# One-hot rows for dense expert gates: one comparison per four tokens, or two per token

## The chip, the cores and the metric

The kernel runs on one core of a Trainium2 chip. The metric is device time in microseconds (us) of one launch; the median of three runs of the kernel before is 4379.02 us (4378.94 to 4389.61). The engines are TensorE (PE in the profile; its weight loads are PEld), VectorE (DVE), ScalarE (ACT), GpSimd (POOL) and SyncE (SP, which issues the transfers).

## The reference, cut to what matters

Two sequences of 256 tokens go through two layers of an encoder. Each layer ends in a feed-forward part with 16384 experts (128 x 128 pairs of sub-keys). For each token, 8 heads choose 16 experts each; the gates are a softmax over each head's 16.

```python
s1, i1 = lax.top_k(sc[:, :, 0], PEER_TOPK)
s2, i2 = lax.top_k(sc[:, :, 1], PEER_TOPK)
cand_s = (s1[..., :, None] + s2[..., None, :]).reshape(t, PEER_HEADS, PEER_TOPK * PEER_TOPK)
cand_i = (i1[..., :, None] * PEER_NKEYS + i2[..., None, :]).reshape(t, PEER_HEADS, PEER_TOPK * PEER_TOPK)
top_s, top_pos = lax.top_k(cand_s, PEER_TOPK)
eidx = jnp.take_along_axis(cand_i, top_pos, axis=-1)
gate = jax.nn.softmax(top_s, axis=-1)
...
u = peer_u[eb]
a = jax.nn.gelu(jnp.einsum('thkd,td->thk', u, xb).astype(jnp.float32))
wgt = (a * gb).astype(xb.dtype)
return jnp.einsum('thk,thkd->td', wgt, peer_v[eb])
```

## The kernel before, in words

The 512 tokens are four tiles of 128. For the last tile the kernel gathers the chosen experts' rows. For the first three (384 tokens, DTOK) it computes all 16384 experts densely and multiplies the activations by a dense gate that is zero where a token did not choose the expert. The stage named "gate" (line 2059 on) builds these dense gates: for each token a 128 x 128 matrix, entry (i, j) being the sum of the gates of those of its 128 slots whose two sub-keys are i and j.

That matrix is a product of two one-hot matrices over the token's 128 slots, which lie on the 128 partitions. `SL.idx[:, 0, t]` and `SL.idx[:, 1, t]` hold the two sub-keys of each slot of token t as floats, `SL.g[:, t]` its gate, and `res.iota` the numbers 0 to 127 in every partition. The first one-hot row of a slot is (iota == key 0), the second (iota == key 1) times the gate; TensorE multiplies the two 128 x 128 matrices (contraction over the slots) into a quarter of a PSUM bank.

Tokens are worked in groups of four (SUB), four groups to a batch (NR = 4 buffers and 4 banks), four batches to a half block of 64 tokens, six half blocks (96 groups) to a layer. The order, engine by engine:

- VectorE (line 2097): waits until TensorE has done with the group that used the buffer (`mm`), then makes both one-hot rows of four tokens by one comparison of broadcast operands, 128 x 1024 values, and raises `ok`. It runs in a loop over batches.
- GpSimd (line 2107) multiplies the second row by the gate for the even groups of a batch; ScalarE (line 2145) does so for the odd groups, one instruction per token with the gate as its scale. Both write a tile of their own (`gh`).
- TensorE (line 2121) waits for the gated row and for a free bank (`cp`) and does the four products. After every odd group it adds one step of a product of the next part's experts (line 2126, "early product"), whose weights SyncE loads for each half block (line 2181). At the start of each half block it waits for that load.
- ScalarE (line 2152) copies each bank into a block of 64 tokens in transposed order, applies the gelu to the early product at the end of a half block (line 2171), and at the beginning of one waits until the block's earlier store is out.
- SyncE stores each finished block of 4 MB (line 2196), then the early product (line 2189), then loads the early weights for the half block after the next. The last block stays in SBUF and is stored in the next stage.

A stage begins and ends with a barrier of all engines. The last instructions of the stage before are VectorE's (lines 2052 and 2053); the next stage ("exp", line 2216 on) is the dense and gathered expert computation. The two layers run the same code in a loop. For comparison, the prediction reads VectorE instructions elsewhere: line 1938 and 1939 (comparisons of 128 columns with constants, the second also multiplies), lines 1577 and 251 (multiplication by one scalar per partition, 256 and 1024 columns), line 2016 (comparisons of 2048 columns, each with a wait), lines 2498, 2524 and 2511 (two tensors; 2511 has a scalar per partition too).

Of the kernel before, what the change touches and what calls it, by code (L numbers as in the profile page):

```python
# [18 lines left out]
ALU = mybir.AluOpType  # L19
ACT = mybir.ActivationFunctionType  # L20
# [5 lines left out]
P = 128  # L26
# [22 lines left out]
DTOK = DENSE * P  # L49
# [2009 lines left out]
def gate_stage(nc, res, SL, last_block, U, V):  # L2059

    PS = res.PS
    SUB = 4
    NR = 4
    BATCH = SUB * NR
    NBLK = DTOK // BLK
    with Stage(nc, "gate") as st:
        oh = st.sb("one_hots", [P, NR, 2, SUB, P])
        gh = st.sb("gated_one_hots", [P, NR, SUB, P])  # L2070
        gb = [st.sb("block", [P, P, BLK]), last_block]
        ok = st.sem("one_hots_ready")
        gp = st.sem("gated_by_pool")
        ga = st.sem("gated_by_scalar")
        mm = st.sem("four_tokens_done")
        cp = st.sem("bank_free")
        so = [st.sem(f"block{i}_stored") for i in range(2)]
        ahead = st.sem("first_expert_tiles_loaded")
        pu = st.sb("early_u", [P, 2, KC, P])
        pa = st.sb("early_a", [P, 2, DTOK])  # L2080
        pu_in = [st.sem(f"early_u{i}_loaded") for i in range(2)]
        pm = st.sem("early_product_done")
        pg = st.sem("early_gelu_done")
        ps = st.sem("early_a_stored")
        PER = BLK // BATCH
        b = st.block()

        def first(it, q):
            return it * BATCH + q * SUB

        @b.vector
        def _(dve):
            with dve.Fori(0, DTOK // BATCH) as it:
                for q in range(NR):
                    dve.wait_ge(mm, it * NR + q + 1)
                    shape = [P, 2, SUB, P]
                    dve.tensor_tensor(oh[:, q], SL.idx[:, :, bass.ds(first(it, q), SUB)][:, :, :, None].broadcast_to(shape),  # L2097
                                      res.iota[:, None, None, :].broadcast_to(shape), ALU.is_equal).then_inc(ok, 1)

        @b.gpsimd  # L2100
        def _(pool):

            with pool.Fori(0, DTOK // BATCH) as it:
                for q in range(0, NR, 2):
                    g = SL.g[:, bass.ds(first(it, q), SUB)][:, :, None].broadcast_to([P, SUB, P])
                    pool.wait_ge(ok, it * NR + q + 1)
                    pool.tensor_tensor(gh[:, q], oh[:, q, 1], g, ALU.mult).then_inc(gp, 1)

        @b.tensor
        def _(pe):  # L2110
            pe.sem_inc(mm, NR)

            def batch(it, half, r):
                for q in range(NR):
                    if q % 2 == 0:
                        pe.wait_ge(gp, it * (NR // 2) + q // 2 + 1)
                    else:
                        pe.wait_ge(ga, it * (NR // 2) + q // 2 + 1)
                    pe.wait_ge(cp, it * NR + q + 1)
                    for k in range(SUB):  # L2120
                        i = pe.matmul(PS[:, q, k * P:(k + 1) * P], gh[:, q, k, :], oh[:, q, 0, k, :],  # L2121
                                      start=True, stop=True)
                    i.then_inc(mm, 1)
                    if q % 2 == 1:
                        k = (r * NR + q) // 2
                        i = pe.matmul(PS[:, 4 + half, 0:DTOK], pu[:, half, k, :], SL.xT[:, k, :],
                                      start=k == 0, stop=k == KC - 1)
                        if k == KC - 1:
                            i.then_inc(pm, 1)

            with pe.Fori(0, NBLK // 2) as pair:
                for half in range(2):
                    pe.wait_ge(pu_in[half], 16 * pair + 16)
                    for r in range(PER):
                        batch((pair * 2 + half) * PER + r, half, r)

        @b.scalar
        def _(act):
            act.sem_inc(cp, NR)

            def gate(it, q):

                act.wait_ge(ok, it * NR + q + 1)
                for k in range(SUB):
                    i = act.activation(gh[:, q, k, :], oh[:, q, 1, k, :], ACT.Copy,
                                       scale=SL.g[:, bass.ds(first(it, q) + k, 1)])
                i.then_inc(ga, 1)

            def take_out(half, it, r, parts):
                for q in parts:  # L2150
                    act.wait_ge(mm, it * NR + NR + q + 1)
                    act.copy(gb[half][:, :, bass.ds(r * BATCH + q * SUB, SUB)].rearrange("p i t -> p t i"),
                             PS[:, q, :].rearrange("p (t i) -> p t i", t=SUB)).then_inc(cp, 1)

            with act.Fori(0, NBLK // 2) as pair:
                for half in range(2):

                    first_it = (pair * 2 + half) * PER
                    gate(first_it, 1)
                    gate(first_it, 3)  # L2160
                    act.wait_ge(so[half], 16 * pair + 16)
                    take_out(half, first_it, 0, (0, 1))
                    with act.Fori(1, PER) as r:
                        it = first_it + r
                        gate(it, 1)
                        take_out(half, it - 1, r - 1, (2, 3))
                        gate(it, 3)
                        take_out(half, it, r, (0, 1))
                    take_out(half, first_it + PER - 1, PER - 1, (2, 3))
                    act.wait_ge(pm, pair * 2 + half + 1)  # L2170
                    act.activation(pa[:, half], PS[:, 4 + half, 0:DTOK], ACT.Gelu_apprx_tanh).then_inc(pg, 1)

        @b.sync
        def _(sp):
            for half in range(2):
                sp.sem_inc(so[half], 16)
                sp.dma_start(SL.ur[:, half], U[half]).then_inc(ahead, 16)
                sp.dma_start(SL.vr[:, half], V[half * P:(half + 1) * P, :]).then_inc(ahead, 16)

            def load(i, half):  # L2180
                sp.dma_start(pu[:, half], U[bass.ds(i * GROUP + EARLY_SEL * GROUP + GROUP - 1, 1)]
                             .rearrange("a p k e -> (a p) k e")).then_inc(pu_in[half], 16)

            load(0, 0)
            load(1, 1)

            def store_early(pair, half, more):
                sp.wait_ge(pg, pair * 2 + half + 1)
                sp.dma_start(res.early[bass.ds(pair * 2 + half + EARLY_SEL, 1)].rearrange("a p t -> (a p) t"),
                             pa[:, half]).then_inc(ps, 16)  # L2190
                if more:
                    load(pair * 2 + half + 2, half)

            def store(pair, half):
                sp.wait_ge(cp, NR + (pair * 2 + half + 1) * (BLK // SUB))
                sp.dma_start(res.gates[:, :, bass.ds((pair * 2 + half) * BLK, BLK)].rearrange("a b t -> b a t"),
                             gb[half][:]).then_inc(so[half], 16)

            with sp.Fori(0, NBLK // 2 - 1) as pair:
                for half in range(2):  # L2200
                    store(pair, half)
                    store_early(pair, half, True)
            store(NBLK // 2 - 1, 0)
            store_early(NBLK // 2 - 1, 0, False)
            store_early(NBLK // 2 - 1, 1, False)
            sp.wait_ge(ps, 16 * NBLK)
            sp.wait_ge(ahead, 64)
            sp.wait_ge(so[0], 16 * (NBLK // 2 + 1))
            sp.wait_ge(so[1], 16 * (NBLK // 2))
# [595 lines left out]
```

## Time and profile before

| | us |
|---|---|
| median of 3 runs | 4379.02 |
| profiled execution, first to last instruction | 4377.0 |
| PE busy | 3997.6 |
| PEld busy | 3424.6 |
| DVE busy | 3043.9 |
| ACT busy | 1512.5 |
| POOL busy | 1384.3 |
| line 2097 (one-hot comparison), 192 instructions | 294.4 |
| line 2145 (gating on ScalarE), 384 instructions | 121.4 |

The span of the profiled execution is its own time as the profile has it; what lies around the span (launch and end) is the difference to the runs, about 2 us. Busy times are sums over the whole span, so an engine's share says little of one stage. In the timeline a row is a run of instructions of one line: its start, its length to the end of the last, and how many; where several short instructions overlap, the length of the row is less than the sum of their durations, and the distance of two starts is what an instruction really costs.

### The profile page before, as it was taken

To read this page: it belongs to the slowest core of one execution; us is meant where nothing else is said; L and a number is where in the kernel's file an instruction comes from. 1 tells how busy PE (TensorE), PEld (TensorE's weight loads), DVE (VectorE), ACT (ScalarE), POOL (GpSimd) and SP (SyncE) were. 2 spreads that over 40 slices of the span, in tenths; PEclk is the share of its full clock that TensorE was granted. 3 is DMA by queue.
4 is the path that set the end of the run, shared out by engine and by line. 5 is a ranking of instruction groups with operands and counts; after the bars stand their busy time and mean duration, and the time that the engine had idled before them with its cause. 6 is when DMAs were issued, how large, how long until landed. Compare 5 with 4: busy or idle time off the path is not lost. (4 is left out here: it accounts for less than half of the span.)

```text
span 4377.0 us, 60302 instructions
## 1 busy us (share of the span) xinstructions
PE 3997.6 (91%) x20042; PEld 3424.6 (78%) x20042; DVE 3043.9 (70%) x5075; ACT 1512.5 (35%) x2288; POOL 1384.3 (32%) x952
## 2 busy tenths in 40 slices
PE   8958898997889999999998689989978999999998
PEld 6757787776678888889876587877766788888897
DVE  3378432598878888888733674335977788888887
ACT  2142322116833333333321523222168233333333
POOL 0044212064433333333201332121544333333332
PEclk9979999999999999999999799999999999999999
DMA  3200322223798888888632003222247988888886
GB/s 117 69 10 1 116 77 73 81 86 100 196 322 296 295 300 297 293 302 279 211 107 59 10 1 125 68 82 79 80 123 212 309 300 297 293 300 298 292 283 207
DMA packets 473558, 770.99 MB, mean 176 GB/s; under 512 B 242896, under 2 KB 293840, under 8 KB 473168
## 3 DMA queue, kind: packets, MB, share of 16 engines
q1 hardware_dynamic: 399696, 500.85, 35.1%
q0 software_dynamic: 73728, 268.47, 18.1%
q8 instruction: 70, 1.15, 0.1%
q14 instruction: 64, 0.52, 0.0%
HBM read 706.57 MB, written 62.65 MB: 176 GB/s over the span
## 5 line engine op out<-in xcount | busy, mean ns | idle before, releaser
L2398 POOL DMA_INDIRECT exp_u_gathered<-in_peer_u,row_experts x256 | 400.0, 1562 | 1174.1 <-DVE exp_row_a L2503 1083.3
L125 PE MATMUL banks<-exp_v_hi,exp_w_hi 128*128 128x512 f32 x1536 | 609.0, 397 | 42.9 <-DVE exp_w_lo L2537 42.9
L126 PE MATMUL banks<-exp_v_hi,exp_w_lo 128*128 128x512 f32 x1536 | 603.1, 393 | 0.0
L127 PE MATMUL banks<-exp_v_lo,exp_w_hi 128*128 128x512 f32 x1536 | 600.4, 391 | 0.0
L125 PE MATMUL banks<-act_hi,exp_uT_hi 128*128 128x384 f32 x1632 | 555.1, 340 | 13.2 <-DVE exp_uT_lo L2498 13.2
L127 PE MATMUL banks<-act_lo,exp_uT_hi 128*128 128x384 f32 x1632 | 554.3, 340 | 0.0
L126 PE MATMUL banks<-act_hi,exp_uT_lo 128*128 128x384 f32 x1632 | 554.1, 340 | 0.0
L2498 DVE TENSOR_TENSOR exp_uT_lo<-uT_raw,exp_uT_hi 128x1024 fp32r<-128x1024 f32 x208 | 254.7, 1225 | 250.6 <-ACT exp_uT_hi L2453 250.6
L2460 ACT CAST exp_v_hi<-v_raw 128x1024 fp32r<-128x1024 f32 x256 | 267.4, 1044 | 427.0 <-PE banks L127 412.3
L125 PEld LDWEIGHTS banks<-exp_v_hi,exp_w_hi 128*128 128x128 f32 x1536 | 289.9, 189 | 126.0 <-DVE exp_w_lo L2537 63.6
L127 PEld LDWEIGHTS banks<-exp_v_lo,exp_w_hi 128*128 128x128 f32 x1536 | 290.4, 189 | 62.7
L2511 DVE SCALAR_TENSOR_TENSOR residual<-v_gathered,exp_row_w,residual 128x1024 f32<-128x1024 f32 x256 | 328.3, 1282 | 15.6
L126 PEld LDWEIGHTS banks<-exp_v_hi,exp_w_lo 128*128 128x128 f32 x1536 | 290.2, 189 | 56.3
L2453 ACT CAST exp_uT_hi<-uT_raw 128x1024 fp32r<-128x1024 f32 x208 | 218.2, 1050 | 331.9 <-PE banks L127 319.8
L2524 DVE TENSOR_TENSOR exp_v_lo<-v_raw,exp_v_hi 128x1024 fp32r<-128x1024 f32 x256 | 312.0, 1219 | 14.9 <-ACT exp_v_hi L2460 14.3
L125 PEld LDWEIGHTS banks<-act_hi,exp_uT_hi 128*128 128x128 f32 x1632 | 307.7, 189 | 16.9 <-DVE exp_uT_lo L2498 14.5
L126 PEld LDWEIGHTS banks<-act_hi,exp_uT_lo 128*128 128x128 f32 x1632 | 307.7, 189 | 2.4
L2398 POOL DMA_INDIRECT v_gathered<-in_peer_v,row_experts x256 | 283.4, 1107 | 82.7 <-issue 77.4
L2097 DVE TENSOR_TENSOR gate_one_hots<-slot_keys,iota 128x1024 f32<-128x1024 f32 x192 | 294.4, 1601 | 20.9 <-PE banks L2121 18.0
L127 PEld LDWEIGHTS banks<-act_lo,exp_uT_hi 128*128 128x128 f32 x1632 | 307.6, 188 | 0.0
L2503 DVE CUSTOM_DVE_ANT_0 exp_u_gathered<-exp_u_gathered,rows 128x1024 f32<-128x1024 f32 x256 | 298.0, 1220 | 0.0
L2121 PEld LDWEIGHTS banks<-gate_one_hots,gate_gated_one_hots 128*128 128x128 f32 x1536 | 187.5, 196 | 114.0 <-issue 44.7
(373 smaller groups left out, 8017.5 us busy)
## 6 DMA issues: line engine op xcount, KB each, us to landing
v_raw<-in_peer_v SPq DMA_DIRECT2D x256, 512.0 KB, 5.4
uT_raw<-in_peer_uT SPq DMA_DIRECT2D x208, 512.0 KB, 5.0
exp_gates<-dense_gates SPq DMA_DIRECT2D x256, 192.0 KB, 5.0
win_project_raw<-in_w_in SPq DMA_DIRECT2D x32, 1024.0 KB, 5.5
dense_gates<-gate_block SPq DMA_DIRECT2D x6, 4096.0 KB, 20.8
sel_early_u<-in_peer_uT SPq DMA_DIRECT2D x40, 512.0 KB, 3.5
cross_raw<-in_w_xkv SPq DMA_DIRECT2D x16, 1024.0 KB, 5.0
wpq_project_raw<-in_peer_wq SPq DMA_DIRECT2D x16, 1024.0 KB, 5.1
```

Of the source, the lines that this page charges most:

```text
L125: pe.matmul(out, lhs[0], rhs[0], start=first, stop=False)
L126: pe.matmul(out, lhs[1], rhs[0], start=False, stop=False)
L127: return pe.matmul(out, lhs[0], rhs[1], start=False, stop=last)
L2097: dve.tensor_tensor(oh[:, q], SL.idx[:, :, bass.ds(first(it, q), SUB)][:, :, :, None].broadcast_to(shape), res.iota[:, None, None, :].broa ...
L2121: i = pe.matmul(PS[:, q, k * P:(k + 1) * P], gh[:, q, k, :], oh[:, q, 0, k, :], start=True, stop=True)
L2398: pool.indirect_dma_start(out, None, table, bass.IndirectOffsetOnAxis(SL.row_idx[:, slot:slot + 1], 0)).then_inc(done, 16)
L2453: act.copy(uh[:, slot], ur[:, slot]).then_inc(uho, 1)
L2460: act.copy(vh[:, e], vr[:, e % 2]).then_inc(vho, 1)
L2498: dve.tensor_tensor(ul[:, slot], ur[:, slot], uh[:, slot].bitcast(F32), ALU.subtract).then_inc(ulo, 1)
L2503: dve.tensor_tensor_reduce(out=gu[:, e], in0=gu[:, e], in1=SL.rows[:], scale=1.0, scalar=0.0, op0=ALU.mult, op1=ALU.add, accum_out=ra[:, e ...
L2511: dve.scalar_tensor_tensor(out=X[:, DENSE, :], in0=gv[:, e], scalar=rw[:, e:e + 1], in1=X[:, DENSE, :], op0=ALU.mult, op1=ALU.add).then_in ...
L2524: dve.tensor_tensor(vl[:, e], vr[:, e % 2], vh[:, e].bitcast(F32), ALU.subtract).then_inc(vlo, 1)
```

## The change

VectorE makes the one-hot rows token by token. Each is one instruction with 128 columns that compares iota with a scalar per partition (the slot's key); the second multiplies by another scalar per partition (the gate) in the same instruction. So there are eight instructions per group where there was one, written out for all 96 groups instead of looped. The gated tile, the gating on GpSimd and on ScalarE and their semaphores go; TensorE reads both rows from the one-hot tile and waits for `ok`. ScalarE's order becomes a plain loop of copies.

```diff
-            with dve.Fori(0, DTOK // BATCH) as it:
-                for q in range(NR):
-                    dve.wait_ge(mm, it * NR + q + 1)
-                    shape = [P, 2, SUB, P]
-                    dve.tensor_tensor(oh[:, q], SL.idx[:, :, bass.ds(first(it, q), SUB)][:, :, :, None].broadcast_to(shape),
-                                      res.iota[:, None, None, :].broadcast_to(shape), ALU.is_equal).then_inc(ok, 1)
-
-        @b.gpsimd
-        def _(pool):
-
-            with pool.Fori(0, DTOK // BATCH) as it:
-                for q in range(0, NR, 2):
-                    g = SL.g[:, bass.ds(first(it, q), SUB)][:, :, None].broadcast_to([P, SUB, P])
-                    pool.wait_ge(ok, it * NR + q + 1)
-                    pool.tensor_tensor(gh[:, q], oh[:, q, 1], g, ALU.mult).then_inc(gp, 1)
+            for n in range(DTOK // SUB):
+                q = n % NR
+                dve.wait_ge(mm, n + 1)
+                for k in range(SUB):
+                    t = n * SUB + k
+                    dve.tensor_scalar(oh[:, q, 0, k, :], res.iota[:], SL.idx[:, 0, t:t + 1], None, ALU.is_equal)
+                    i = dve.tensor_scalar(oh[:, q, 1, k, :], res.iota[:], SL.idx[:, 1, t:t + 1], SL.g[:, t:t + 1],
+                                          ALU.is_equal, ALU.mult)
+                i.then_inc(ok, 1)
...
-                    if q % 2 == 0:
-                        pe.wait_ge(gp, it * (NR // 2) + q // 2 + 1)
-                    else:
-                        pe.wait_ge(ga, it * (NR // 2) + q // 2 + 1)
+                    pe.wait_ge(ok, it * NR + q + 1)
                     pe.wait_ge(cp, it * NR + q + 1)
                     for k in range(SUB):
-                        i = pe.matmul(PS[:, q, k * P:(k + 1) * P], gh[:, q, k, :], oh[:, q, 0, k, :],
+                        i = pe.matmul(PS[:, q, k * P:(k + 1) * P], oh[:, q, 1, k, :], oh[:, q, 0, k, :],
                                       start=True, stop=True)
...
-                    gate(first_it, 1)
-                    gate(first_it, 3)
                     act.wait_ge(so[half], 16 * pair + 16)
-                    take_out(half, first_it, 0, (0, 1))
-                    with act.Fori(1, PER) as r:
-                        it = first_it + r
-                        gate(it, 1)
-                        take_out(half, it - 1, r - 1, (2, 3))
-                        gate(it, 3)
-                        take_out(half, it, r, (0, 1))
-                    take_out(half, first_it + PER - 1, PER - 1, (2, 3))
+                    with act.Fori(0, PER) as r:
+                        take_out(half, first_it + r, r)
```

## Rows read from the trace of the kernel before

**Rows 1.** By stretch: length, busy of PE, PEld, DVE, ACT, POOL, clock, DMA, GB/s
```profile
1033.80:1174.00 140.20, 121.79 (x814) 97.76 (x814) 137.88 (x90) 137.45 (x271) 80.45 (x45) 0.98 0.64 166
...
3212.00:3352.00 140.00, 121.56 (x812) 97.21 (x812) 137.55 (x90) 137.56 (x270) 81.21 (x45) 0.98 0.63 165
```

**Rows 2.** List by line, 1033 to 1175 us: busy, mean ns, idle before, releaser
```profile
L2097 DVE TENSOR_TENSOR gate_one_hots<-slot_keys,iota 128x1024 f32<-128x1024 f32 x91 | 140.5, 1612 | 9.8 <-PE banks L2121 9.3
...
L2107 POOL TENSOR_TENSOR gate_gated_one_hots<-gate_one_hots,slot_gates 128x512 f32<-128x512 f32 x45 | 82.0, 1822 | 66.3 <-DVE gate_one_hots L2097 66.3
L2145 ACT ACTIVATE gate_gated_one_hots<-gate_one_hots,slot_gates 128x128 f32<-128x128 f32 x177 | 56.0, 392 | 2.1 <-DVE gate_one_hots L2097 2.0
```

**Rows 3.** Timeline of VectorE in the stage: start, length, line, count, idle before
```profile
1020.88 5.47 DVE L2097 TENSOR_TENSOR gate_one_hots<-slot_keys,iota 128x1024 f32<-128x1024 f32 x4 [0.83 <-DVE row_experts L2053]
1033.82 1.23 DVE L2097 TENSOR_TENSOR gate_one_hots<-slot_keys,iota 128x1024 f32<-128x1024 f32 x1 [7.47 <-PE banks L2121]
...
1162.96 14.82 DVE L2097 TENSOR_TENSOR gate_one_hots<-slot_keys,iota 128x1024 f32<-128x1024 f32 x10 [0.63 <-PE banks L2121]
```

**Rows 4.** Timeline of VectorE, comparisons with constants, 128 columns
```profile
991.88 0.22 DVE L1939 TENSOR_SCALAR sel_past_row_start<-sel_best_positions_f 128x128 f32<-128x128 f32 x1
...
992.42 0.22 DVE L1939 TENSOR_SCALAR sel_past_row_start<-sel_best_positions_f 128x128 f32<-128x128 f32 x1
```

**Rows 5.** Timeline of VectorE, one scalar per partition, and two long comparisons
```profile
16.14 2.08 DVE L251 TENSOR_SCALAR win_norm_xn<-residual,win_norm_rs 128x1024 f32<-128x1024 f32 x3 [1.13 <-POOL win_norm_rs L228]
...
601.87 0.61 DVE L1577 TENSOR_SCALAR mixer_out<-mixer_out,cross_inverse 128x256 f32<-128x256 f32 x2
602.40 2.28 DVE L1520 TENSOR_TENSOR cross_lo<-cross_raw,cross_hi 128x2048 fp32r<-128x2048 f32 x1
...
996.06 4.49 DVE L2016 TENSOR_TENSOR sel_eq<-sel_position_ranks,iota 128x2048 f32<-128x2048 f32 x2
```

**Rows 6.** List by line, VectorE, whole span, shapes apart
```profile
L2511 DVE SCALAR_TENSOR_TENSOR residual<-v_gathered,exp_row_w,residual 128x1024 f32<-128x1024 f32 x256 | 328.3, 1282 | 15.6
L2524 DVE TENSOR_TENSOR exp_v_lo<-v_raw,exp_v_hi 128x1024 fp32r<-128x1024 f32 x256 | 312.0, 1219 | 14.9 <-ACT exp_v_hi L2460 14.3
...
L2498 DVE TENSOR_TENSOR exp_uT_lo<-uT_raw,exp_uT_hi 128x1024 fp32r<-128x1024 f32 x208 | 254.7, 1225 | 250.6 <-ACT exp_uT_hi L2453 250.6
...
L2016 DVE TENSOR_TENSOR sel_eq<-sel_position_ranks,iota 128x2048 f32<-128x2048 f32 x16 | 35.9, 2285 | 0.0
...
L1577 DVE TENSOR_SCALAR mixer_out<-mixer_out,cross_inverse 128x256 f32<-128x256 f32 x32 | 9.9, 350 | 0.6
...
L251 DVE TENSOR_SCALAR win_norm_xn<-residual,win_norm_rs 128x1024 f32<-128x1024 f32 x6 | 4.2, 749 | 2.3 <-POOL win_norm_rs L228 2.3
```

**Rows 7.** Timeline of ScalarE at the end of the stage, layer 1
```profile
1177.91 1.28 ACT L2145 ACTIVATE gate_gated_one_hots<-gate_one_hots,slot_gates 128x128 f32<-128x128 f32 x4
1179.09 3.62 ACT L2152 COPY last_gates<-banks 128x512 f32 x4
1182.52 0.51 ACT L2171 ACTIVATE gate_early_a<-banks 128x384 f32<-128x384 f32 x1
1185.76 1.99 ACT L2453 CAST exp_uT_hi<-uT_raw 128x1024 fp32r<-128x1024 f32 x2 [2.73 <-SPq L2325]
```

**Rows 8.** Timeline of TensorE: pairs of groups early in the stage, and its end
```profile
1038.55 1.95 PE L2121 MATMUL banks<-gate_one_hots,gate_gated_one_hots 128*128 128x128 f32 x16
...
1040.98 1.99 PE L2121 MATMUL banks<-gate_one_hots,gate_gated_one_hots 128*128 128x128 f32 x16
...
1180.69 0.81 PE L2126 MATMUL banks<-v_gathered,gate_early_u 128*128 128x384 f32 x2
```

**Rows 9.** Timeline from one half block to the next; landing of the early weights
```profile
1106.12 1.15 PE L2121 MATMUL banks<-gate_one_hots,gate_gated_one_hots 128*128 128x128 f32 x8 [0.42 <-ACT gate_block L2152]
...
1106.79 0.53 ACT L2171 ACTIVATE gate_early_a<-banks 128x384 f32<-128x384 f32 x1
...
1126.29 0.53 SPq L2181 DMA_DIRECT2D gate_early_u<-in_peer_uT  x1
...
gate_early_u<-in_peer_uT SPq DMA_DIRECT2D x1, 512.0 KB, 4.4
```

More of the change, by code:

```diff
@@ L2069, in gate_stage @@
         oh = st.sb("one_hots", [P, NR, 2, SUB, P])
-        gh = st.sb("gated_one_hots", [P, NR, SUB, P])
         gb = [st.sb("block", [P, P, BLK]), last_block]
         ok = st.sem("one_hots_ready")
-        gp = st.sem("gated_by_pool")
-        ga = st.sem("gated_by_scalar")
         mm = st.sem("four_tokens_done")
@@ L2139, in _, with take_out @@
             act.sem_inc(cp, NR)
[L2141 to L2150, printed above, removed]
+            def take_out(half, it, r):
+                for q in range(NR):
                     act.wait_ge(mm, it * NR + NR + q + 1)
```

## The prediction

> **What bounds the kernel now.** I read the page's slices first: TensorE is busy nearly everywhere except in a few stretches, and one of them, seen once per layer, is the stage that builds the dense gates (1021 to 1186 us in layer 1, 3198 to 3363 us in layer 2). The change touches nothing else, and the stage is closed on both sides by a barrier, so what it gains or loses there lands on the end of the kernel unchanged, twice.
>
> Then the table by stretches [rows 1]: in the 140 us of steady state VectorE is busy 137.9 us and ScalarE 137.5 us, both 98%; TensorE's matmuls 121.8 us at a granted clock of 0.98; GpSimd 80 us. Layer 2 has the same numbers within 0.4 us. The list by line [rows 2] says what they do: VectorE one 128x1024 comparison per group of four tokens, 1612 ns in the mean; GpSimd the gating of every second group (1822 ns); ScalarE the gating of the other groups (four instructions of 392 ns, which overlap) besides copying every bank out.
>
> The timeline gives the period [rows 3]. VectorE makes four groups ahead of the first matmul, then sits 7.47 us until TensorE has its first early tile, and makes the fifth group from 1033.82 on. The last ten begin at 1162.96 and end 14.82 us later, at 1177.78. So 92 groups take 143.96 us: **1.565 us each**. That is the number the change competes with.
>
> **What is removed.** The comparison over two one-hot rows of four tokens (96 per layer), GpSimd's 48 multiplications per layer, ScalarE's 192 scalings per layer. ScalarE keeps 96 copies per layer: four of them in a row took 3.62 us [rows 7], under 1 us each, so ScalarE falls well below the period. GpSimd has nothing left.
>
> **What is added.** Eight VectorE instructions of 128x128 f32 per group in place of one. Four take one per-partition scalar (the key), four take two (the key and the gate). What counts is the distance from start to start, for short instructions overlap:
> - With constants only, 128 wide: five starts from 991.88 to 992.42 [rows 4], so 0.135 us apart, though each shows 0.22 us. Half of these take one operation and half two (compare, then multiply), at the same price: the second operation is free.
> - With one scalar per partition, 256 wide: from 601.87 until the next instruction starts at 602.40, two in 0.53 us, 0.265 each; by their common length, 0.61 less one duration of 0.350 [rows 5, 6], 0.26. 1024 wide: (2.08 - 0.749) / 2 = 0.666.
> - The slope between the last two is (0.666 - 0.263) / 768 = 0.525 ns per column. So 128 wide comes to 0.263 - 128 x 0.525 ns = 0.196, by the wide one alone 0.666 - 896 x 0.525 ns = 0.196, and I take **0.197**. Against 0.135 with constants, one scalar per partition costs 0.06 us. Two-tensor instructions of 1024 columns say the same: 1282 ns with such a scalar, 1219 and 1225 without [rows 6].
> - With two scalars per partition there is no row. From below: 0.197, where the second is fetched together with the first (0.135, the constant form, would be the lowest conceivable). From above: each is fetched in turn and costs its 0.062, so 0.259. One scalar already delays its instruction by the whole 0.06 and nothing of it hides under the previous instruction, which looks like a separate step ahead of the stream; I take **0.259**, a step per scalar, as nearest to what one scalar shows, and keep 0.197 for the range.
>
> A group is then 4 x 0.197 + 4 x 0.259 = 1.824 us; with a free second scalar 8 x 0.197 = 1.576 us.
>
> **What lies beside it.** The wait for a free buffer stands ahead of the first of the eight. It is met long before: the buffer was used four groups earlier, and TensorE needs about 1.22 us per group (2.43 us from one pair's first matmul to the next [rows 8]). A wait already met costs nothing: the two comparisons of 2048 columns, each with its wait, took 4.49 us together where two mean durations are 4.57 [rows 5, 6]. TensorE now waits for VectorE's count alone. Its early product rides on every second group as before. The four groups at the start take 7.3 us, inside the 10.7 us before TensorE's first matmul; the fifth still begins when TensorE releases it. SyncE's stores and early loads come later by the lengthened half block (16 x 0.26 = 4 us) and have that much more room. That the code is now written out 96 times instead of looped I put at nothing: the constant-only instructions [rows 4] are such written-out code, 0.135 us an instruction, and no gap stands between them. If that cover fails, it shows as gaps on VectorE, which the upper end of the forecast's own range holds up to 0.05 us a group.
>
> **The tail** gets shorter. Before, the last comparison ends at 1177.78, ScalarE gates (1177.91), the last matmuls follow, the copies and the gelu end at 1183.03 and the next stage starts at 1185.76 [rows 7]: 8.0 us. After it, 0.13 for the signal, about 1.0 for eight matmul records, 0.1, a copy of about 1.0, the gelu 0.5, the same 2.73 to the next stage: 5.5 us. Gain 2.5 us per layer.
>
> **Sum** per layer: 92 x 1.824 - 143.96 = +23.8, less 2.5: +21.3 us. Twice: +43 us. The profiled execution's span is 4377.0 us and the median of the runs 4379.02, 2 us more; on the median: **4422 us**. VectorE is late throughout; nothing else in the stage comes within 20% of it.
>
> **Rivals.**
> 1. *The second scalar comes free.* 92 x 1.576 - 143.96 = +1.0, less 2.5: -1.5 us per layer, -3 us in all: 4376 us, no change (at 0.196, 4375). It speaks for it that the second operation is free [rows 4]; against it, that the first scalar's fetch hides under nothing. It decides wherever a two-scalar instruction starts less than 0.21 us after its predecessor.
> 2. *The fetch is half hidden*, 0.228 per two-scalar instruction: 1.70 us a group, +10 us per layer, 4399 us.
> 3. *Much faster: scalars cost nothing in a run of short instructions.* 8 x 0.135 = 1.08 us a group, VectorE stops being the bound. Then TensorE's 1.22 would be, but from the third half block on SyncE's early load is: the gelu that frees the buffer starts 0.67 us after the next half's first matmul (1106.12, 1106.79), the load is issued only at 1126.29, behind the 4 MB store, and lands 4.4 us later [rows 9], so a half can't be shorter than 24.4 us against 16 x 1.565 = 25.0 now. Halves of 19.6, 24.4, 24.4, 24.4, 24.4 and 19.6 us end at 1168.4 where TensorE now ends at 1181.5 [rows 8]: -13 us per layer, 4353 us. Against it stand the rows with one scalar [rows 5]. The Trainium skill (VectorE: DVE Perf Modes, The TRN2 errata) prices such an instruction at 58 cycles plus half its columns whatever its scalars, an estimate of 127 ns and 1.02 us a group; this trace shows 135 ns with constants and disagrees with it for a scalar per partition.
> 4. *No overlap, or one element per cycle.* If each instruction waits for the one before it to end, the distances are the durations: 0.350 - 0.067 = 0.283 with one scalar, to 0.345 with two: 2.26 to 2.51 us a group, +61 to +85 us per layer, 4501 to 4548 us. If two scalars cost the double rate (the slope of 0.525 ns doubled, +0.067 each), the price falls in between. Against both: overlap and slope in [rows 4, 5]. The Trainium skill (VectorE: DVE Perf Modes, Rules for kernel authors) holds that the pipe drains after every instruction, so that their number is what to keep low; its section on the drain adds that an unheld successor starts earlier, and the trace, 0.135 against 0.22, agrees with the latter.
>
> **Chances.** One step per scalar 0.48 (its own range 4412 to 4436, for 0.195 to 0.2 per instruction, 0.06 to 0.065 for the second scalar and up to 0.05 us per group of gaps); free second scalar 0.36; half hidden 0.04; no overlap or single rate 0.07; nothing for scalars 0.05. What a measurement can tell from no change is 0.3%, 13 us. Slower by more: 0.48 + 0.04 + 0.07 = 0.59. Within: 0.36. Faster: 0.05. The range runs from the free second scalar with some luck (4370) to the upper end of the forecast (4436) and leaves out rivals 3 and 4.
>
> **What would show it.** In the new profile VectorE should have 768 instructions per layer on the two new lines, no gaps between them after the fifth group, and 1.82 us from group to group; the two-scalar ones should last about 0.345 us and the others 0.283. If both last the same, rival 1 holds. ScalarE should be busy about 60% of the stage, GpSimd not at all, TensorE should wait for VectorE only, and the stage should last about 186 us instead of 165. The forecast is wrong if the group period is under 1.7 us, or if gaps stand between VectorE's instructions (waits, fetching of code) that carry the difference.

## The result

The changed kernel takes 4435.48 us (median of four runs, 4421.03 to 4457.77) against 4384.32 for the kernel before beside it (4378.94 to 4399.0): a ratio of **1.0107, interval 1.0071 to 1.0143**. It is slower, by about 1%. The profiled execution spans 4432.5 us, 55.5 more than the one before. Timed again beside the later experiments (the last one below) the ratio was 1.0097, interval 1.0063 to 1.0131.

By stretches, the steady state of the gate stage after the change (columns as in [rows 1]):

```profile
1033.80:1190.00 156.20, 129.78 (x796) 96.14 (x796) 156.20 (x692) 94.07 (x94) 0.00 (x0) 0.99 0.57 148
```

VectorE is busy all of it, 100% where it was 98%; ScalarE fell from 98% to 60%, GpSimd to nothing. VectorE is the only engine left that sets the pace. The list by line, 1033 to 1200 us, which answers to [rows 2]:

```profile
L2096 DVE TENSOR_SCALAR gate_one_hots<-iota,slot_keys,slot_gates 128x128 f32<-128x128 f32 x368 | 128.8, 350 | 0.0
L2109 PE MATMUL banks<-gate_one_hots 128*128 128x128 f32 x755 | 109.1, 289 | 27.7 <-DVE gate_one_hots L2096 27.6
L2095 DVE TENSOR_SCALAR gate_one_hots<-iota,slot_keys 128x128 f32<-128x128 f32 x368 | 106.6, 290 | 5.7 <-PE banks L2109 5.7
```

The busy times of the two VectorE lines add up to 235 us in a stretch of 167: they overlap, and 350 ns is not what such an instruction costs. That is in the timeline of VectorE (answers to [rows 3]):

```profile
1020.62 0.28 DVE L2095 TENSOR_SCALAR gate_one_hots<-iota,slot_keys 128x128 f32<-128x128 f32 x1 [0.68 <-PEq L2102]
...
1033.61 0.29 DVE L2095 TENSOR_SCALAR gate_one_hots<-iota,slot_keys 128x128 f32<-128x128 f32 x1 [5.66 <-PE banks L2109]
...
1100.31 0.35 DVE L2096 TENSOR_SCALAR gate_one_hots<-iota,slot_keys,slot_gates 128x128 f32<-128x128 f32 x1
1100.56 0.29 DVE L2095 TENSOR_SCALAR gate_one_hots<-iota,slot_keys 128x128 f32<-128x128 f32 x1
1100.76 0.35 DVE L2096 TENSOR_SCALAR gate_one_hots<-iota,slot_keys,slot_gates 128x128 f32<-128x128 f32 x1
...
1199.84 0.35 DVE L2096 TENSOR_SCALAR gate_one_hots<-iota,slot_keys,slot_gates 128x128 f32<-128x128 f32 x1
```

From the start of one instruction to the next, in the median: 0.196 us after the one with one scalar (768 of them last 0.287), 0.256 after the one with two (0.348). From the fifth group's first instruction at 1033.61 to the end of the last at 1200.19 it is 166.58 us for 92 groups, **1.811 us each** where it was 1.565. The end of the stage on ScalarE (answers to [rows 7]):

```profile
1201.53 1.02 ACT L2132 COPY last_gates<-banks 128x512 f32 x1 [0.78 <-PE banks L2109]
...
1205.61 1.99 ACT L2425 CAST exp_uT_hi<-uT_raw 128x1024 fp32r<-128x1024 f32 x2 [2.74 <-SPq L2297]
```

The next stage begins 5.42 us after VectorE's last instruction, against 8.0 before. From its first comparison to the next stage, the gate stage takes 185.0 us in layer 1 where it took 164.9: **+20.1 us**, and +19.8 in layer 2.

Twice 20 is 40, and the two profiled executions are 55.5 us apart. The rest lies in a stage that the change does not touch, the delta rule (line 900 to 1300) of layer 2: from its first instruction on line 977 to the next stage's first on line 1564 it took 301.1 us before and 316.9 after, 15.8 more. One line of VectorE in it (layer 2), first before, then after:

```profile
L1128 DVE TENSOR_TENSOR dlta_T<-dlta_T,level_masks 128x512 f32<-128x512 f32 x24 | 23.6, 982 | 2.4 <-ACT dlta_T L1111 2.4
```

```profile
L1128 DVE TENSOR_TENSOR dlta_T<-dlta_T,level_masks 128x512 f32<-128x512 f32 x24 | 34.0, 1415 | 2.4 <-ACT dlta_T L1111 2.4
```

The same 24 instructions of the same shape, 982 ns or 1415 ns. Whether the change brings this on is a question for the last experiment.

### The profile page after: what moved, and what is told of

The parts are those of the page before. It is cut to its first block and busy times, and to the rows that moved or that the text cites. A ratio compares the mean times of both kernels' runs of the same rounds, so it can differ in the third digit from the quotient of the medians.

```text
span 4432.5 us, 60078 instructions
## 1 busy us (share of the span) xinstructions
PE 4030.7 (91%) x20042; PEld 3433.5 (77%) x20042; DVE 3113.3 (70%) x6419; ACT 1417.4 (32%) x1904; POOL 1203.1 (27%) x856
## 5 line engine op out<-in xcount | busy, mean ns | idle before, releaser
L2109 PEld LDWEIGHTS banks<-gate_one_hots 128*128 128x128 f32 x1536 | 189.7, 194 | 153.2 <-DVE gate_one_hots L2096 126.9
L2109 PE MATMUL banks<-gate_one_hots 128*128 128x128 f32 x1536 | 223.3, 290 | 80.2 <-DVE gate_one_hots L2096 56.2
```

What stands on the lines that cost most here:

```text
L2109: i = pe.matmul(PS[:, q, k * P:(k + 1) * P], oh[:, q, 1, k, :], oh[:, q, 0, k, :], start=True, stop=True)
```

## The experiments

The theory: each per-partition scalar is fetched in a step of its own of 0.06 us, and VectorE's stream alone sets the stage. The rivals blame the number of short instructions, the written-out code, or hold that something else in the stage would have been late anyway. "Gate stage" is always the time from VectorE's first one-hot instruction to the next stage in layer 1 of the profiled execution (164.9 us before, 185.0 after). Run times of the kernel before beside these runs: median 4394 us, 4369 to 4420; the ratios are against those.

**One scalar fewer.**

```diff
-dve.tensor_scalar(..., SL.idx[:, 1, t:t + 1], SL.g[:, t:t + 1], ALU.is_equal, ALU.mult)
+dve.tensor_scalar(..., SL.idx[:, 1, t:t + 1], 1.0, ALU.is_equal, ALU.mult)
```

> The changed kernel with the gate taken out of the second instruction: it multiplies by the constant 1.0, so its gates are all 1 (part of the computation left out). Same eight instructions per group, same code, same waits; only the second per-partition scalar of four of them is gone. Theory (each per-partition scalar is fetched in a step of its own, 0.06 us): all eight start 0.197 us apart, 1.576 us a group instead of 1.81, the stage 92 x 0.235 = 21.6 us shorter per layer than the changed kernel's 185.0 us, about 163.4, and the time 43 us under the changed kernel, within 0.3% of the kernel before. Rival A (the number of short instructions or the written-out code costs, not the scalars): 1.81 us a group and no change against the changed kernel. Rival B (two operations with a scalar cost more than one): the four second instructions stay at 0.257.

Measured: gate stage 163.3 us, ratio to the kernel before 0.9994 (0.9965 to 1.0022). VectorE's timeline, where line 2096 is the one that lost its second scalar:

```profile
1099.94 0.27 DVE L2095 TENSOR_SCALAR gate_one_hots<-iota,slot_keys 128x128 f32<-128x128 f32 x1
1100.13 0.27 DVE L2096 TENSOR_SCALAR gate_one_hots<-iota,slot_keys 128x128 f32<-128x128 f32 x1
1100.33 0.28 DVE L2095 TENSOR_SCALAR gate_one_hots<-iota,slot_keys 128x128 f32<-128x128 f32 x1
```

All starts are now 0.196 us apart in the median. Without the second scalar the stage is 21.7 us shorter than the changed kernel's, more than the 20.1 us by which the change had lengthened it; both rivals fall, for number, code and the second operation are all still there.

**No scalars.**

```diff
-dve.tensor_scalar(oh[:, q, 0, k, :], res.iota[:], SL.idx[:, 0, t:t + 1], None, ALU.is_equal)
+dve.tensor_scalar(oh[:, q, 0, k, :], res.iota[:], float(t % P), None, ALU.is_equal)
-dve.tensor_scalar(..., SL.idx[:, 1, t:t + 1], SL.g[:, t:t + 1], ALU.is_equal, ALU.mult)
+dve.tensor_scalar(..., float(t % P), 0.5, ALU.is_equal, ALU.mult)
```

> The changed kernel with constants in place of the keys and the gate (part of the computation left out: every slot gets the same keys). Theory: eight instructions 0.135 us apart, 1.08 us a group, VectorE is no longer the bound; then the early load behind the 4 MB store sets half blocks of 24.4 us from the third on, stage 151 to 153 us per layer against 164.9 before, time about 4353. Rival A (short instructions cost, not scalars): 1.81 us a group, no change against the changed kernel. Rival C (TensorE alone sets the pace once VectorE is fast): 1.22 us a group throughout, stage about 133 us, time about 4315.

Measured: gate stage 149.1 us, ratio 0.9937 (0.9908 to 0.9966), 28 us less. VectorE, and TensorE at the start of the third and fifth half block:

```profile
1051.13 0.22 DVE L2096 TENSOR_SCALAR gate_one_hots<-iota 128x128 f32<-128x128 f32 x1
1051.27 0.22 DVE L2095 TENSOR_SCALAR gate_one_hots<-iota 128x128 f32<-128x128 f32 x1
```

```profile
1096.45 3.75 PE L2109 MATMUL banks<-gate_one_hots 128*128 128x128 f32 x16 [5.58 <-DMA gate_early_u<-in_peer_uT]
...
1143.97 3.43 PE L2109 MATMUL banks<-gate_one_hots 128*128 128x128 f32 x16 [5.44 <-DMA gate_early_u<-in_peer_uT]
```

0.135 to 0.14 us apart, as with constants elsewhere: VectorE is no longer the bound, and TensorE waits for the early load as rival 3 had it. The pattern is a little different from the forecast: it waits once per pair of half blocks, 47.5 us apart (23.8 per half block, not 24.4), hence 149 instead of 151 to 153 us. The rival that TensorE alone would set the pace (133 us) falls. Over the three kernels the distance goes from 0.135 to 0.196 to 0.256 us, 0.06 for each scalar. That price is shown; that it is a fetch in a step of its own is a reading of it which no run here takes apart further.

**In a loop.**

```diff
-for n in range(DTOK // SUB): ...  t = n * SUB + k
+with dve.Fori(0, DTOK // BATCH) as it: ...  t = bass.ds(first(it, q) + k, 1)
```

> The changed kernel with its eight instructions per group in a loop over batches as before, the token taken from a register, instead of written out 96 times. Theory (written-out code costs nothing, VectorE's streams set the pace): the loop is no faster; where the address registers hide behind the running instruction, 1.81 us a group as in the changed kernel; where each of the 57 ns register steps that the kernel before shows per instruction stands in the open, 8 x 0.057 more, 2.27 us a group, +42 us per layer. Rival A (written-out code costs): the group gets shorter than 1.81 us, towards 1.58, and the time falls towards the kernel before.

Measured: gate stage 184.3 us, ratio 1.0069 (1.0041 to 1.0098). The distances of the starts are those of the changed kernel, and the register steps (first row, of VectorE's queue) hide:

```profile
L2095 DVEq FUSED_REGOPS  x768: 65/65/65, 1021.9 to 3392.2; - x192
```

```profile
1100.20 0.33 DVE L2096 TENSOR_SCALAR gate_one_hots<-iota,slot_keys,slot_gates 128x128 f32<-128x128 f32 x1
1100.46 0.27 DVE L2095 TENSOR_SCALAR gate_one_hots<-iota,slot_keys 128x128 f32<-128x128 f32 x1
1100.65 0.33 DVE L2096 TENSOR_SCALAR gate_one_hots<-iota,slot_keys,slot_gates 128x128 f32<-128x128 f32 x1
```

Written-out code costs nothing here, and a loop with an address step before every instruction costs nothing either.

**What GpSimd had cost.** The kernel before, with the function for GpSimd gone and TensorE taking the even groups' second rows as they are:

```diff
-                        pe.wait_ge(gp, it * (NR // 2) + q // 2 + 1)
+                        pe.wait_ge(ok, it * NR + q + 1)
...
+                        row = oh[:, q, 1, k, :] if q % 2 == 0 else gh[:, q, k, :]
```

> The kernel before with GpSimd's gating left out: the even groups go to TensorE ungated (part of the computation left out), ScalarE gates the odd ones as before. It asks what the removed GpSimd work had cost VectorE. Theory: VectorE's 1612 ns comparison is 1226 ns stretched while GpSimd works, so without GpSimd it is 1.22 to 1.23 us every time and VectorE is idle a fifth of the stage; ScalarE, 98% busy before, then sets the pace at about 1.53 us a group, so the stage is only 2 to 5 us shorter per layer and the time 4 to 10 us. Rival D (the stretch has another cause): the mean stays at 1.6 us.

Measured: gate stage 157.8 us, ratio 0.9956 (0.9917 to 0.9996). The list by line, 1033 to 1172 us, and the stretch 1033 to 1170:

```profile
L2096 DVE TENSOR_TENSOR gate_one_hots<-slot_keys,iota 128x1024 f32<-128x1024 f32 x92 | 110.6, 1224 | 32.9 <-PE banks L2112 29.5
```

```profile
1033.00:1170.00 137.00, 123.17 (x826) 104.81 (x825) 110.28 (x92) 133.93 (x276) 0.00 (x0) 0.96 0.65 170
```

The comparison that took 1612 ns in the mean [rows 2] takes 1224 without GpSimd beside it. So the change did take something off VectorE; it gave 0.39 us per group back and put 0.59 on. The stage gained 7.1 us, more than the 2 to 5 expected: ScalarE's gating now comes every 2.90 us (median, once per pair of groups) where it came every 3.10, and 3.06 had been expected. I had read its 98% as its limit, and it had partly been paced by VectorE.

The 1612 ns are a mean of two kinds. In the trace of the kernel before, GpSimd's multiplication begins 0.2 us after an even group's comparison has ended and lies beside the two comparisons that follow. The odd group's takes 1211 ns in the median, no more than alone; GpSimd's instruction takes 1860 ns, where the shortest two of layer 1 take 1042; and the next even group's comparison takes 2055 ns. So the two engines do not slow each other evenly: in turn one goes through at its own length and the other's instruction is 0.8 us longer. Why they take turns is not shown here.

**A version between the two.** Three kernels mix the ways: ScalarE gates some groups as before, the others are made by one comparison of 512 columns and four instructions with two scalars; GpSimd does nothing. The first takes the even groups so:

```diff
+                rows = 2 if by_scalar(q, n // NR % PER) else 1      # by_scalar: q % 2 == 1
+                i = dve.tensor_tensor(oh[:, q, 0:rows], ..., ALU.is_equal)
+                if rows == 1:
+                    for k in range(SUB):
+                        i = dve.tensor_scalar(oh[:, q, 1, k, :], res.iota[:], SL.idx[:, 1, t:t + 1], SL.g[:, t:t + 1],
+                                              ALU.is_equal, ALU.mult)
```

> Half of the change: the even groups, which GpSimd gated, are done as in the change for their gated row (one comparison of 512 columns for the first rows, four instructions with two scalars for the second rows); the odd groups stay as before, one comparison of 1024 columns and ScalarE's gating. Theory (VectorE's stream sets the pace, the scalars cost what they cost): an even group 0.60 + 4 x 0.257 = 1.63 us, an odd one 1.14 to 1.22, 1.385 to 1.425 in the mean; ScalarE then sets the pace with the 1.465 us that it showed without GpSimd's work, or SyncE's early load with 24.2 us a half block (1.51). Stage 156 to 160 us per layer against 164.9 before, time 10 to 18 us under the kernel before. Rival (any instruction with two scalars makes the stage slower than before): over 165 us.

The second leaves ScalarE 7 groups of 16 (`q == 1 or (q == 3 and r < 3)`):

> As the half change, but ScalarE gates 7 of 16 groups instead of 8 and VectorE 9, to even the two out: VectorE 1.416 to 1.45 us a group, ScalarE about 1.39. Theory: both are under what SyncE's early load allows, so the half blocks from the third on last about 24.2 us whatever the engines do; stage 156 to 159 us, the same as the half change within 2 us. Rival (the engines still set the pace): 92 x 1.43, stage about 152 us.

The third changes SyncE's order:

```diff
-                    store(pair, half)
-                    store_early(pair, half, True)      # waits for the gelu, stores, then loads
+                    sp.wait_ge(pg, pair * 2 + half + 1)
+                    load(pair * 2 + half + 2, half)
+                    store_early(pair, half)
+                    store(pair, half)
```

> As the 7-of-16 mix, and SyncE issues the next early load, then the early store, and only then the 4 MB store of the block, so the load no longer waits behind it. Theory: the early load falls off the path and VectorE's and ScalarE's 1.42 to 1.45 us a group set the pace: stage 151 to 154 us per layer, time 24 to 28 us under the kernel before. Rival (the early load was not what held the mix): no change against the mix.

Measured: gate stages 157.9, 153.3 and 151.2 us; ratios 0.9957 (0.9931 to 0.9984), 0.9966 (0.9942 to 0.999) and **0.9948 (0.9927 to 0.9969)**. The half change comes out as expected. For the mix the forecast of 156 to 159 us failed, and its rival, that the engines set the pace (152 us), was nearer: TensorE waits 14.4 us for the early load, the stage's first 10.3 included, so only 4.1 on two later occasions. Loading first reaches the 151 to 154 us forecast for it, but brings 2.1 us in layer 1 and 3.2 in layer 2 and not the 5 between the two forecasts. The intervals of the three ratios overlap: it is the stage times that rank the three kernels, not the run times. In the third kernel VectorE and ScalarE are both at 98% again (columns as in [rows 1]):

```profile
1033.80:1160.00 126.20, 114.55 (x799) 98.58 (x799) 124.53 (x285) 123.80 (x245) 0.00 (x0) 0.99 0.69 177
```

It beats the kernel before by about 0.5% (23 us) and the changed one by about 1.5%, the best of the versions that leave nothing out. The change's new instruction is worth having where it stands in for GpSimd, and not where it also replaces the wide comparison and ScalarE's gating.

**The changed kernel again, and the stage beside the point.** No edit.

> The changed kernel unaltered, timed again beside the others. It asks how much of its distance to the kernel before is the gate stage and how much is a stage that the change does not touch (the delta stage, which took 301 or 304 us in some layers of the runs so far and 317 to 320 in others). Theory: gate stage 185 us per layer again, and the distance to the kernel before, where neither is hit, 40 to 43 us; the delta stage falls in one or the other of its two lengths by chance, in any kernel. Rival (the change brings the long delta stage on): its second layer's delta stage is long again, and the distance is 55 us every time.

Measured: gate stage 184.4 us, ratio 1.0097 (1.0063 to 1.0131), span 4422.8 us. The delta stage took 299.9 and 300.0 us in this execution, and the line that was stretched is not (layer 2):

```profile
L1128 DVE TENSOR_TENSOR dlta_T<-dlta_T,level_masks 128x512 f32<-128x512 f32 x24 | 23.4, 975 | 2.4 <-ACT dlta_T L1111 2.4
```

Over the ten profiled executions of this study that stage took 300 to 302 us in 12 of 20 layers and 313 to 318 in 8, from line 977's first instruction to line 1564's first in the same layer (the 304 and 320 us in the expectation count from the last instruction on line 977 in layer 2 to the last on line 1564, about 3 us more). Three of the eight stand in layer 1 of the one-scalar kernel, of the half change and of the mix, and one in layer 1 of the kernel without scalars, where no changed instruction has run yet; one stands in layer 2 of the kernel without GpSimd's gating, which has none of the new instructions at all. So the long stage does not need the change. The only profile of the kernel before has both stages short, but of its 28 runs beside the first four experiments 12 lie at 4369 to 4382 us, 12 at 4390 to 4405 and 4 at 4413 to 4416: steps of about 17 us, as none, one or both long stages would make (argued, for these runs have no profile).

The distance, with both stages short, is 4422.8 - 4377.0 = 46 us, above the 40 to 43 expected. Of it 39 is the gate stage twice, and 6 lie between the beginning of layer 1's expert stage and layer 2's delta stage, 1293.1 us here and 1287.0 in the kernel before; this stretch has nothing of the change in it and took 1285 to 1293 us over the ten profiles. In the eight long delta stages the instruction on line 1128 runs beside GpSimd's work for 1.01 to 1.02 us of its duration in the mean, in the twelve short ones for 0.53 to 0.54, so VectorE and GpSimd fall on each other more there, as in the gate stage before. What decides between the two was not tried.

## Why the prediction was right

- *VectorE sets the stage before, at 1.565 us a group.* It held, but only with GpSimd at work: the wide comparison needs 1.22 us alone, and without GpSimd ScalarE, 98% busy, held the stage at 157.8 us.
- *One scalar 0.197 us, two 0.259.* Measured 0.196 (which is what the rows had given) and 0.256. This was the step on which everything hung, and the one for which there was no row: that the first scalar's price hides under nothing was a fair guide to the second's. Rival 1, at 0.36 the nearest, fails by the same row; had it held, the time would have been that of the one-scalar kernel, level with the kernel before.
- *1.824 us a group:* 1.811. *Tail 2.5 us shorter:* 2.6. *+21.3 us per layer:* +20.1 and +19.8. *+43 us:* 40 in the gate stages.
- *4422 us:* the median was 4435, 51 above the kernel before, and the profiled execution 55.5 above its counterpart. The sum lacked a term, for a stage that lies 15 us longer or shorter by chance: a profile of the kernel before in which both layers were short could not show it, but the run at 4389.61 beside two at 4379 was a hint that steps of 10 us occur, and I passed over it. The base of the sum was low by the same cause: 55 later runs of the kernel before have a median of 4394, 15 above the 4379.02 that the sum started from, and 40 us on top of 4394 is about what was measured. The range's upper end of 4436, reached for gaps of 0.05 us a group that did not occur, held the median by half a microsecond and for the wrong reason: that the absolute time fell inside is luck, while the difference of 43 us is not.
- *Waits, loop, code: nothing.* All held: where the wait for a buffer stands between two groups, the distance is 0.256 us like any other after two scalars.
- *Rival 3* was right about what comes next (the early load) and too pessimistic by 0.6 us per half block about its price (its own rows add up to 0.67 + 19.50 + 4.4 = 24.6 us, not 24.4). *Rival 4*, no overlap, is excluded by the timeline: starts are 0.196 apart where the duration is 0.287. Its other half, that two scalars halve the rate, the prediction priced wrongly: 0.197 + 0.067 is 0.264 us an instruction, 1.844 a group and 4425 us in all, inside the forecast's own range and not beyond it. Only the distance can tell the two apart, 0.256 measured against 0.264, and the second scalar adding the same 0.06 as the first; no instruction with two scalars and more columns was tried, which would settle it by more than 8 ns. The Trainium skill (VectorE: DVE Perf Modes, The TRN2 errata) prices all three forms at 58 cycles plus half the columns, an estimate of 127 ns; the runs show 135 with constants, which is near it, and 196 and 256 with one and two scalars, which are not.

## What to carry to other kernels

Price a short VectorE instruction by the distance of two starts and not by its duration, and count its per-partition scalars: each added 0.06 us to a 128-column instruction whose bare price was 0.135, while a second operation was free. Eight such instructions lost against one wide comparison of 1.22 us. Before an engine's work is taken away, ask what it cost its neighbours: here GpSimd's help stretched VectorE's comparison by a third in the mean, so the best version tried dropped GpSimd and kept ScalarE.

## What was not expected of the hardware

- Durations can differ where distances do not. In the first profile of the changed kernel the instructions last 287 and 348 ns in the median, in the second 269 and 329, with the same 0.196 and 0.256 us between their starts and the same stage within 0.7 us.
- TensorE, after 5.58 us of waiting in the kernel without scalars, took 3.75 us for 16 matmul records that otherwise take 1.95; the granted clock of that stretch was 0.50, the 1.2 GHz level, and 1.00, the 2.4 GHz level, both before the wait and 8 us after it. The first two pairs of groups after this wait of 5.58 us take 7.87 us, where the two before it took 4.86 with the clock at 1.00: 3 us on top of the wait.
- The delta stage's two lengths, about 16 us apart, in two profiles of the very same kernel.
